# Delta-rule stages in a new order, compressions apart, and filler matmuls ahead of the output transposes

**Trace summary.** The page is one execution under the profiler, slowest core; times in us unless marked ns, Lnnn a source line. Parts: engine busy times, 40 slices in busy tenths (PEclk is TensorE's granted clock), DMA queues, the critical chain, the costliest instruction groups (busy, mean ns, idle before and its releaser), DMA issues.

```text
span 3483.1 us, 49479 instructions
## 1 busy us (share of the span) xinstructions
PE 3325.4 (95%) x19522; PEld 2826.2 (81%) x19522; DVE 1897.5 (54%) x2074; ACT 1566.3 (45%) x1845; POOL 178.6 (5%) x185
## 2 busy tenths in 40 slices
PE   8997899899999999989999999999899999998999
PEld 6886788788778888977888888888777888898787
DVE  4456654554555556654555555554645555584554
ACT  4446344344543545534444444354445444463443
POOL 0000000100000003030000000000310000003000
PEclk9998899899999999899999999999989999998999
DMA  6542255355255555404555546555412556552164
GB/s 212 190 126 82 93 194 182 116 181 188 96 170 187 170 191 171 135 26 145 184 182 188 174 150 196 192 181 188 155 64 74 192 169 200 186 160 74 57 193 137
DMA packets 423770, 535.46 MB, mean 154 GB/s; under 512 B 21122, under 2 KB 370798, under 8 KB 423632
## 3 DMA queue, kind: packets, MB, share of 16 engines
q1 hardware_dynamic: 421840, 528.76, 46.7%
q0 software_dynamic: 1792, 4.72, 0.5%
HBM read 532.36 MB, written 1.05 MB: 153 GB/s over the span
## 4 chain that ended last, share of the span: by engine, by line
PE 92%; DVE 5%; ACT 3%; issue 1%; DMA 0%; SPq 0%; ACTq 0%; DVEq 0%
PE banks L133 24%; PE banks L135 24%; PE banks L134 23%; PE banks L130 3%; PE banks L131 3%; PE banks L132 3%; PE banks L318 2%; PE banks L1679 2%; DVE w_lo L114 1%; PE banks L253 1%; PE banks L1629 1%; ACT w_hi L106 1%; PE banks L1118 1%; PE banks L1130 0%; ACT xT_hi L191 0%
## 5 line engine op out<-in xcount | busy, mean ns | idle before, releaser
L114 DVE TENSOR_TENSOR w_lo<-raw,w_hi 128x2048 fp32r<-128x2048 f32 x514 | 1180.1, 2301 | 679.1 <-ACT w_hi L106 679.1
L106 ACT ACTIVATE w_hi<-raw 128x2048 fp32r<-128x2048 f32 x514 | 981.9, 1916 | 572.4 <-PE banks L135 468.1
L133 PE MATMUL banks<-w_hi,xT_hi 128*128 128x512 f32 (+2 forms) x2736 | 1052.1, 385 | 71.0 <-issue 33.2
L135 PE MATMUL banks<-w_hi,xT_lo 128*128 128x512 f32 (+2 forms) x2736 | 1038.0, 379 | 0.0
L134 PE MATMUL banks<-w_lo,xT_hi 128*128 128x512 f32 (+2 forms) x2736 | 1036.7, 379 | 0.0
L133 PEld LDWEIGHTS banks<-w_hi,xT_hi 128*128 128x128 f32 x2736 | 524.7, 192 | 169.3 <-issue 43.5
L135 PEld LDWEIGHTS banks<-w_hi,xT_lo 128*128 128x128 f32 x2736 | 524.4, 192 | 96.0
L134 PEld LDWEIGHTS banks<-w_lo,xT_hi 128*128 128x128 f32 x2736 | 525.3, 192 | 90.4
L133 PE MATMUL banks<-w_hi,hidT_hi 128*128 128x512 f32 x1056 | 411.9, 390 | 0.0
L135 PE MATMUL banks<-w_hi,hidT_lo 128*128 128x512 f32 x1056 | 411.1, 389 | 0.0
L134 PE MATMUL banks<-w_lo,hidT_hi 128*128 128x512 f32 x1056 | 411.0, 389 | 0.0
(11 more groups left out here) (418 smaller groups left out, 2491.2 us busy)
## 6 DMA issues: line engine op xcount, KB each, us to landing
raw<-ffn_w_gate_up SPq DMA_DIRECT2D x352, 512.0 KB
raw<-ffn_w_down SPq DMA_DIRECT2D x264, 512.0 KB
raw<-ffn_w_gate SPq DMA_DIRECT2D x88, 512.0 KB
raw<-ffn_w_up SPq DMA_DIRECT2D x88, 512.0 KB
raw<-gdn_w_in SPq DMA_DIRECT2D x64, 512.0 KB
raw<-sc_w_in SPq DMA_DIRECT2D x24, 512.0 KB
raw<-rg_w_in SPq DMA_DIRECT2D x32, 336.0 KB
raw<-nsa_w_in SPq DMA_DIRECT2D x20, 512.0 KB
```

Of the source, the lines that this page charges most:

```text
L106: c.nc.scalar.activation(c.w_hi[r][:], c.raw[r][:], ACT.Copy).then_inc(c.sem("w_hi_split"), 1)
L114: c.nc.vector.tensor_tensor(c.w_lo[r][:], c.raw[r][:], c.w_hi[r][:].bitcast(F32), ALU.subtract).then_inc(c.sem("w_lo_split"), 1)
L133: mm(out, x_hi, w_hi, start=start, stop=False)
L135: return mm(out, x_lo, w_hi, start=False, stop=stop)
```

**Timings so far.**

| what | value |
|---|---|
| time, median of 3 runs | 3485.33 us |
| profiled execution, its own time | 3484.82 us |
| its span in the profile | 3483.1 us |
| TensorE busy (PE) | 3325.4 us, 95% |
| VectorE busy (DVE) | 1897.5 us, 54% |
| ScalarE busy (ACT) | 1566.3 us, 45% |
| GpSimd busy (POOL) | 178.6 us, 5% |
| mean granted TensorE clock | 0.968 of full speed |
| share of the chain that ended last | PE 92%, DVE 5%, ACT 3% |

**Task.**

```python
def gdn_mixer(h, w_in, conv_w, A_log, dt_bias, out_norm, w_out):      # H = 8 heads, dk = dv = 128
    proj = h @ w_in
    qkv, gate, a, b = jnp.split(proj, [n_qkv, n_qkv + H * dv, n_qkv + H * dv + H], axis=-1)
    qkv = jax.nn.silu(causal_depthwise_conv_2(qkv, conv_w))
    q, k, v = jnp.split(qkv, [H * dk, 2 * H * dk], axis=-1)
    q = l2norm(q.reshape(B, S, H, dk))
    k = l2norm(k.reshape(B, S, H, dk))
    beta = jax.nn.sigmoid(b)
    g = -jnp.exp(A_log) * jax.nn.softplus(a + dt_bias)
    o = gated_delta_rule_chunked(q, k, v, g, beta)     # chunks of 64: an inverse of I + A, then a scan
    o = rmsnorm(o, out_norm) * jax.nn.silu(gate.reshape(B, S, H, dv))
    return o.reshape(B, S, H * dv) @ w_out

def nsa_mixer(...):
    q, kc, vc, ks, vs, kw, vw, gates = jnp.split(h @ w_in, splits, axis=-1)
    ...
    kc = rmsnorm(compress(kc, 0), k_norm[0])      # blocks of 32 tokens -> gelu(blocks @ w1 + b1) @ w2 + b2
    vc = compress(vc, 1)
    ...
    o = gates[..., 0:1] * o_c + gates[..., 1:2] * o_s + gates[..., 2:3] * o_w
    return o @ w_out
```

**Change tried.**

- Delta-rule stage: the twelve convolution steps are split into two and ten, and the 16-column projection stands between them. It is computed transposed (weights stationary, 256 tokens streamed) and brought to token order by two transposes. The sums of squares go beside the ten steps, eight matmuls to a step; the cumulated decay, its transposition and the transposes of the keys go there too; the spreading follows the last of them. The transposes of the values stand behind gate step 0, the key and query products behind gate step 1. VectorE reads the gate and masks the first half of the products between gate steps, and the splits of the next slabs that stood between gate steps move behind the inverse.
- Sparse stage: the order of projections is first compression, one key/value projection, second compression, other key/value projection; the 48 gate columns are computed transposed too.
- Ahead of the transposes of a mixer's output TensorE does 28 matmuls without use (delta rule) or 14 (both attentions).
- The delta-rule masks are made one stage earlier.

```diff
+def pe_busy(c, bank, n):
+    for _ in range(n):
+        c.nc.tensor.matmul(c.bank[bank][:, 0:3 * P], c.ident_bf[:], c.causal_bf[:], start=True, stop=True)
...
 def pe_to_operand(c, pe, st, src, ready, count):
     m = st.operand
+    pe_busy(c, 0, (2 if st.kind == "gdn" else 1) * BUSY_MATMULS)
     pe.wait_ge(c.sem(ready), count)
...
 def pe_gdn(c, pe, st):
-    def beside_gate(s):
-        if s == 0:
-            pe.wait_ge(c.sem("gdn_squares"), 8 * (u + 1))
+    def beside_qkv(s):
+        s += qa.steps
+        if s == 2:
+            pe.wait_ge(c.sem("projection_read"), ab.step + 1)
             for t in range(TOKS):
-                for n in range(16):
+                last = tr(c.bank[7][:, t * 16:(t + 1) * 16], v.abT[:, t * P:(t + 1) * P], c.ident[0:16, 0:16])
+            last.then_inc(c.sem("gdn_gc"), 1)
+        if s < 10:
+            pe.wait_ge(c.sem("gdn_squares"), 8 * u + s - 1)
+            for n in (2 * s - 4, 2 * s - 3):
+                for t in range(TOKS):
                     last = mm(c.bank[3][:, t * 16 + n:t * 16 + n + 1], v.sq[:, n, t * P:(t + 1) * P], c.ones[:, 0:1],
                               start=True, stop=True)
...
+        if s == 9:
+            pe.wait_ge(c.sem("gdn_activated"), 12 * u + 8)
+            pe.wait_ge(c.sem("gdn_gcT"), u + 1)
+            to_tokens(8).then_inc(c.sem("gdn_tokens"), 1)
+        if s == 11:
             pe.wait_ge(c.sem("gdn_tokens_read"), 2 * u + 1)
...
+    def beside_gate(s):
+        if s == 0:
+            pe.wait_ge(c.sem("gdn_gaps"), 2 * u + 2)
+            pe.wait_ge(c.sem("gdn_activated"), 12 * u + 12)
+            to_tokens(16).then_inc(c.sem("gdn_tokens"), 1)
+        if s == 1:
+            pe.wait_ge(c.sem("gdn_tokens_read"), 2 * u + 2)
+            for b in range(2):
...
+                            last = mm(c.bank[4 + 2 * b + t][rows_of(ch), h4 * P:(h4 + 1) * P], v.cv[:, 8 + h, tok],
+                                      v.cv[:, h:h + 9:8, tok], start=True, stop=True)
+                    last.then_inc(c.sem("gdn_products"), 1)
...
-    pe_project(c, pe, qkv, norm=st.norm)
+    pe_project(c, pe, qa, norm=st.norm)
     pe_project(c, pe, ab)
+    pe_project(c, pe, qb, after=beside_qkv)
     pe_project(c, pe, gate, after=beside_gate)
...
 def dve_gdn(c, dve, st):
+    def read_gate(s):
+        dve.wait_ge(c.sem("slab_used"), gate.slab + s + 1)
+        copy(v.gate[:, :, s * PCOLS:(s + 1) * PCOLS], projection_view(c, gate, (gate.step + s) % 3)
+             ).then_inc(c.sem("projection_read"), 1)
+
+    read_gate(0)
+    dve_split(c, dve, next_split(gate, 0, 0))
+    read_gate(1)
+    first_level(0)
+    read_gate(2)
+    read_gate(3)
+    first_level(1)
     for m in range(1, len(LEVELS)):
...
+    dve_split(c, dve, next_split(gate, 1, 0))
+    dve_split(c, dve, next_split(gate, 2, 0))
...
     new_values(3)
+    dve_split(c, dve, next_split(gate, 3, 0))
...
 def pe_nsa(c, pe, st):
     pe_project(c, pe, w1k, operand=block_rows(0))
+    pe_project(c, pe, w_s)
     pe_project(c, pe, w1v, operand=block_rows(1))
-    pe_project(c, pe, w_kv, after=beside_w_kv)
+    pe_project(c, pe, w_w, ready=beside_w_w)
+    second_layer()
+    pe.wait_ge(c.sem("projection_read"), w_s.step + 1)
+    queries(v.p, 2, 3)
+    queries(v.p, 3, b1 + 4)
     pe_project(c, pe, w_gates)
...
 def model(nc, x, out, w, small):
-        return Stage("gdn", projections=[P_(w_in, 0, 12, "feat", loop=False), P_(w_in, 4096, 1, "tok", width=16),
-                                         P_(w_in, 3072, 4, "tok"), wide(w["gdn_w_out_2"][turn], 0, 2)])
+        return Stage("gdn", projections=[P_(w_in, 0, 2, "feat"), P_(w_in, 4096, 1, "feat", width=16),
+                                         P_(w_in, 512, 10, "feat", loop=False), P_(w_in, 3072, 4, "tok"),
+                                         wide(w["gdn_w_out_2"][turn], 0, 2)])
...
-                                       P_(w_cmp[1], 0, 1, "rows", slabs=2, operand_cols=(0, CMP_ROWS)),
-                                       wide(w_nsa, KS, 2), P_(w_nsa, GATES, 1, "tok", width=3 * HEADS),
+                                       P_(w_cmp[0], 0, 1, "rows", slabs=2, operand_cols=(0, CMP_ROWS)), wide(w_nsa, KS, 1),
+                                       P_(w_cmp[1], 0, 1, "rows", slabs=2, operand_cols=(0, CMP_ROWS)), wide(w_nsa, KW, 1),
+                                       P_(w_nsa, GATES, 1, "feat", width=3 * HEADS),
```

More of the change, by code:

```diff
@@ L244, in pe_norm @@
     if n and (st.kind != "ffn" or st.source.post is not None):
-        for _ in range(BUSY_MATMULS if st.source.post is None else 2 * BUSY_MATMULS):
-            c.nc.tensor.matmul(c.bank[NORM_BANKS[1]][:, 0:3 * P], c.ident_bf[:], c.causal_bf[:], start=True, stop=True)
+        pe_busy(c, NORM_BANKS[1], BUSY_MATMULS if st.source.post is None else 2 * BUSY_MATMULS)
     for m, t in PARTS:
@@ L573, in step_loop, with next_split @@
         straight(s)
+def next_split(pr, s, q):
+    n, r, before = slab_number(pr.slab + pr.slabs * s + q, 0)
+    return n + RING, r, before + 1
 def sp_project(c, sp, pr):
@@ L604, in one @@
         lo, hi = pr.cols
-        tiles = {"tok": TOKS, "feat": 2, "rows": 1}[pr.form]
+        tiles = {"tok": TOKS, "feat": pr.feature_tiles, "rows": 1}[pr.form]
         if pr.two_banks:
@@ L630, in one @@
                 x = slice(lo, hi)
-                w = slice(base + tile * pr.width // 2, base + (tile + 1) * pr.width // 2)
-                out = c.bank[bank][0:pr.width // 2, tile * (hi - lo):(tile + 1) * (hi - lo)]
+                m = pr.width // tiles
+                w = slice(base + tile * m, base + (tile + 1) * m)
+                out = c.bank[bank][0:m, tile * (hi - lo):(tile + 1) * (hi - lo)]
             x_hi, x_lo = operand(k) if operand else (c.xT_hi[0:pr.rows, k, x], c.xT_lo[0:pr.rows, k, x])
@@ L1517, in pool_gdn @@
         pool.dma_start(dst, src).then_inc(c.sem("gdn_small_loaded"), 16)
-    if u == 0:
-        pool_gdn_masks(c, pool, v)
-    pool.wait_ge(c.sem("gdn_root"), u + 1)
     pool.wait_ge(c.sem("gdn_tokens_read"), 2 * u + 1)
[L1523 to L1527, removed]
+    pool.wait_ge(c.sem("gdn_eg"), u + 1)
     for b in range(2):
@@ L1605, in pe_gdn @@
     mm, tr = tensor.matmul, tensor.transpose
-    qkv, ab, gate, w_out = st.projections
-    spread_bank = ((gate.step + 1) % 3, 3)
+    qa, ab, qb, gate, w_out = st.projections
+    spread_bank = (4, 5)
     def rows_of(ch):
@@ L1655, in beside_gate @@
                 last.then_inc(c.sem("gdn_gc_spread"), 1)
-    pe_project(c, pe, qkv, norm=st.norm)
+    def beside_gate(s):
[5 more added lines that the diff above has]
+            pe.wait_ge(c.sem("gdn_tokens_read"), 2 * u + 2)
+            for b in range(2):
+                for t in range(TOKS):
+                    for h4 in range(4):
+                        h = 4 * b + h4
+                        for ch in range(2):
+                            tok = chunk_of(t, ch)
+                            last = mm(c.bank[4 + 2 * b + t][rows_of(ch), h4 * P:(h4 + 1) * P], v.cv[:, 8 + h, tok],
+                                      v.cv[:, h:h + 9:8, tok], start=True, stop=True)
+                    last.then_inc(c.sem("gdn_products"), 1)
+            pe.wait_ge(c.sem("gdn_kd_scale"), 2 * u + 2)
+            mm(c.bank[3][:, 0:2 * G_MATS], c.ones[0:G_MATS, :], flat(v.last), start=True, stop=True
+               ).then_inc(c.sem("gdn_products"), 1)
+    pe_project(c, pe, qa, norm=st.norm)
     pe_project(c, pe, ab)
+    pe_project(c, pe, qb, after=beside_qkv)
     pe_project(c, pe, gate, after=beside_gate)
[L1660 to L1673, removed]
     pe.wait_ge(c.sem("projection_read"), gate.step + gate.steps)
@@ L1765, in act_gdn, with activated @@
     v, scalar, u = gdn_views(c), c.nc.scalar, st.turn
-    qkv, ab, gate, w_out = st.projections
+    qa, ab, qb, gate, w_out = st.projections
     act.wait_ge(c.sem("gdn_small_loaded"), 64 * (u + 1))
-    def activated(s):
-        act.wait_ge(c.sem("projection_read"), qkv.step + s + 1)
+    first_tap = act_first_tap(c, v.cv, v.taps, G_TAPS - 1)
+    def activated(s, step):
+        act.wait_ge(c.sem("projection_read"), step + 1)
         tiles = v.cv[:, 2 * s:2 * s + 2, :]
@@ L1774, in activated, with beside_qkv @@
         if s < 8:
-            act.wait_ge(c.sem("gdn_activated"), qkv.steps * u + s + 1)
+            act.wait_ge(c.sem("gdn_activated"), 12 * u + s + 1)
             scalar.activation(v.sq[:, 2 * s:2 * s + 2, :], v.cv[:, 2 * s:2 * s + 2, :], ACT.Square
                               ).then_inc(c.sem("gdn_squares"), 1)
-    act_project(c, act, qkv, act_first_tap(c, v.cv, v.taps, G_TAPS - 1), after=activated)
+    def beside_qkv(s):
+        s += qa.steps
+        activated(s, qb.step + s - qa.steps)
+        if s == 3:
+            scalar.activation(v.a_log, v.a_log, ACT.Exp).then_inc(c.sem("gdn_exp_a"), 1)
+            act_softplus_exp(c, act, v.mag, v.e, "gdn_mag", u + 1, "gdn_exp")
```

(177 more changed lines are left out.)

90 lines of the change are left out of this document (43 added, 47 removed).

**Predicted.** TensorE is busy 95% of the span, so only its waits and low-clock work count. Two delta-rule stages 40, sparse stage 4 and 6, less 3 for filler, make 47, taken as 45: 3440 us, range 3418 to 3464.

**Outcome.** About level: a run takes 0.38% less time than it did.

The changed kernel takes 3470.96 us (median of 7 runs, 3469.29 to 3474.69) where the kernel before takes 3484.41 (7 runs in the same comparison). The ratio is 0.9962, with a 95% interval of 0.9952 to 0.9973: faster by 13.5 us, or 0.4%, against the 45 us that were forecast. The profiled execution has a span of 3468.8 us.

The account below looks back on a forecast made before the run.

Parts of the forecast that it names:

- the filler: Ahead of the delta-rule output transposes: fits an idle stretch and ends the low clock behind it, 4 us a stage.
- 16 us a delta-rule stage: Delta-rule stage: 3 us from each of two gate steps, 5.4 sums, 1 narrow product, 4 from the inversion's wait.
- among steps that run at the full clock: Delta-rule stage: the sums of squares, spread eight to a convolution step, escape the low clock and save 5.4 us.
- its sum of 20: Delta-rule stage: all gains there, the 4 us behind the output transposes included, some 20 us a stage, 40 for two.
- The rival that was named: Short sums and added VectorE/ScalarE work slow twenty convolution steps by 5 us each: about 3540 us; chance of slower 0.05.
- The wait ahead of the inverse: Delta-rule stages: TensorE's wait for VectorE, 15.4 us in both stages, loses about half, 4 us a stage.
- The 64 one-column sums: Delta-rule stage: column sums of squares, 10.72 us at the low clock, save 5.4 us when spread among convolution steps.
- In the two attentions the filler was to cost 3 us: Ahead of the attention stages' output transposes: useless matmuls cost about 3 us, since the wait there is short.
- A key projection between the two compressions: Sparse stage: it covers most of a 5.5 us wait for weights, saving 4 us.
- The turned gates product: Sparse stage: the clock-0.50 stretch behind the narrow gates product shrinks, 6 us at a guess, as waits for ScalarE remain.

**Why the prediction was wrong.**

**The outcome.** The change made the kernel 13.5 us faster (3484.41 to 3470.96 us). Nearly all of it is the sparse attention: put into the old kernel alone, its change gave 10.2 us (3484.33 to 3474.12). The delta-rule stages and the filler together brought the remaining 3.

**The step that failed.** The prediction put 16 us a delta-rule stage on the work that moves in front of and beside the gate steps, on the ground that the sums would stand "among steps that run at the full clock", and had no term for a wait of TensorE in the new places. Each stage went from 235.5 and 233.5 us to 232.5 and 231.9 only. TensorE took its products in the order in which the program has them (in the 5.3 us ahead of one small product it did nothing else), and two of the moved ones stand one step too early: the sum of the decay behind convolution step 5, and its transposition behind step 6. VectorE makes the inputs of both as the last thing of a step, behind the taps that read TensorE's result (2.6 us) and a weight split (2.2 us); for the sum of the decay 15 small operations (3.2 us) come on top. TensorE waited 2.9 and 5.3 us for them in each stage, and the steps behind the waits ran at the low clock for part of their time, in the first stage 7.8 and 7.6 us instead of 5.8.

**The proof.** With these two products one step later and nothing else changed, the kernel took 3445.38 us, 25.6 us less, and the delta-rule stages 218.7 and 219.1 us, 16.9 and 14.4 us below the old kernel. (The old second stage took 233.5 us in the trace used here, but 235.5 in two others with the same instructions in it.) That is about what the prediction had counted for the moved work, 16 us a stage; its sum of 20 had 4 us of the filler on top. In the first stage the 13.9 us between the changed kernel and this one are 8.2 us of waiting, 3.7 us of the two steps at the low clock, 0.8 us in the small products, and 1.2 us of a gate step that was longer at the low clock; this last need not come from the waits, as in the second stage the same gate step was slow in both kernels (7.3 and 7.2 us, against 5.9 undisturbed).

**The rival that was named.** The prediction's way to a slower kernel was that short sums and added VectorE and ScalarE work pull the convolution steps to the low clock, at 5 us a step. Two of the ten steps did slow down, by 1.5 to 1.9 us each, but not for the sums or the added load as such: with the waits gone, the same sums and the same work of VectorE and ScalarE stand in steps at a clock of 1.00. The added work counted only through the place at which TensorE asked for its result.

**What held in the delta-rule stages.** The wait ahead of the inverse was to lose about half, and fell from 15.4 to 6.1 us in both stages together. The 64 one-column sums were to take 5.4 us instead of 10.7, and take 6.3 as eight groups of 0.79.

**The filler.** This is a second term that failed. The filler, matmuls without use ahead of the output transposes, was to end the low clock behind them in a delta-rule stage and bring 4 us. It brought about 1: the transposes, up to the projection, take 4.1 and 4.0 us with it and 5.1 without, but the output projection behind them shows no gain (22.1 to 24.0 us with it, 22.1 to 25.0 without, over all traces). It fits into the idle time, but is over 2.5 us before the transposes, and the output projection still shows a clock of 0.66 in the window in which it had 0.64. A weight split that the change puts between the last values and the last gating on VectorE lies on the path here too: from the end of the scan to the transposes it is 7.2 us, against 6.5 before. In the two attentions the filler was to cost 3 us, and it cost 2 to 3, all of it in the forgetting attention: that stage takes 93.5 us with it in three traces and 90.5 to 91.4 without it in four, and 1.6 us of this is its output projection, which is slower with the filler than without it. In the sparse attention it is 6.0 us from the last head to the output projection, with the filler or without. Over the whole kernel, 3469.02 us without it and 3470.96 with it cannot be told apart.

**What held in the sparse stage.** A key projection between the two compressions was to save 4 us of a wait for weights: with the new order alone the old kernel fell by 4.9 us. The turned gates product was to shorten the stretch at the low clock by 6 us, called a guess: it brought 5.3 in the old kernel, the difference between 3479.41 us and 3474.12, and 7.5 in the changed one; the stretch went from 34 to 24 us. That a guess of 6 came so near is luck.

**What to carry to other kernels.**

When work is moved into a busy pipeline, price the wait at its new place as well as the work: ask when the engine that makes its input reaches it, counting what stands ahead of it in that engine's own order. Here the engine that runs ahead needed one more step each time: the transposition, whose input comes from VectorE's reading of step 6, stood free of waits behind step 7, and the sum of the decay, whose input comes from the reading of step 4 and a longer row of operations, behind step 6 and not yet behind step 5. One step for the two products was worth 25.6 us, nearly twice the gain of the whole change. And a wait on TensorE is to be charged with the low clock behind it: here 8.2 us of waiting came with 3.7 us more in the two steps behind it.

**What the runs showed of the hardware.**

Eight one-column products (0.8 us) between steps of 256 columns leave the granted clock at 1.00, where 64 of them in a row (10.72 us) stood in a slice with 0.50 though TensorE counted as busy for all of its 8 us. A busy share of 100% is no sign of the high clock.

The same wait does not always bring the low clock. In the kernel with the two products moved, TensorE waited 2.54 us ahead of the output transposes in both delta-rule stages; in the first the output projection took 23.8 us, in the second 22.1, at the full clock. The first projection of the sparse stage took 21.9 us in four of the kernels (before and after among them), 23.3 in one and 24.6 in two, with the same instructions. The Trainium skill ("TensorE: Matmul & The Clock Gate", section "What's actually happening") says that the point at which the clock changes varies, as what sets it does not start over with the kernel. The traces agree that it varies, by 1.7 and 2.7 us of time in these two projections; why it does, no run here shows. A stage of one execution can so be set against the same stage of another only to about 3 us, and a small effect, such as that of the filler, counts only where the same rows agree over several traces.
